# Two PSUM banks and 512-column products in the up projections of four FFNs

**Profile.** How to read it: one execution, slowest core, us unless ns; L and a number is a source line. 1 busy time by engine, 2 the same in 40 slices (tenths; PEclk the granted TensorE clock), 3 DMA queues, 4 the chain that set the end, 5 groups by cost and what they waited for, 6 DMA issues and landing times.

```text
span 2064.7 us, 36780 instructions
## 1 busy us (share of the span) xinstructions
PE 2051.9 (99%) x15426; PEld 1962.7 (95%) x15426; DVE 1678.1 (81%) x2490; ACT 1060.8 (51%) x1290; POOL 248.8 (12%) x176
## 2 busy tenths in 40 slices
PE   9999999999999999999999999999999999999998
PEld 9999999899999989979989999999988999989997
DVE  8888897888789788898996668677798996758775
ACT  6887354456755434355545445434346445445442
POOL 0212065000006500001201001100000300000110
PEclk9999999999999999999999999999999999999999
DMA  7553555554245455544554445545544554535543
GB/s 266 195 190 137 186 183 186 175 214 151 103 144 184 158 200 209 184 159 148 204 184 180 167 144 183 178 169 206 184 171 150 190 184 183 184 132 178 182 166 119
DMA packets 58292, 361.82 MB, mean 175 GB/s; under 512 B 6736, under 2 KB 9360, under 8 KB 21136
## 3 DMA queue, kind: packets, MB, share of 16 engines
q1 hardware_dynamic: 58128, 359.48, 49.3%
HBM read 358.37 MB, written 1.08 MB: 174 GB/s over the span
## 4 chain that ended last, share of the span: by engine, by line
PE 96%; DVE 2%; ACT 1%; issue 0%; DMA 0%; POOL 0%; SPq 0%; DVEq 0%; ACTq 0%
PE acc L637 68%; PE acc L646 11%; PE acc L636 7%; PE acc L768 1%; PE acc L766 1%; PE acc L767 1%; DVE w_lo L1196 1%; PE acc L971 1%; PE pA L1020 1%; ACT w_hi L2066 0%; DMA raw<-in_wide 0%; PE pC L814 0%; PE pB L1044 0%; PE pD L1131 0%; PE pB L1106 0%
## 5 line engine op out<-in xcount | busy, mean ns | idle before, releaser
L637 PE MATMUL acc<-in_both,w_hi 128*128 128x256 f32 x7408 | 1346.6, 285 | 2.8 <-issue 1.5
L637 PEld LDWEIGHTS acc<-in_both,w_hi 128*128 128x128 f32 x7408 | 1156.9, 192 | 8.1 <-issue 4.3
L637 PE MATMUL acc<-in_both,w_lo 128*128 128x256 f32 x4656 | 1147.8, 283 | 0.1
L1196 DVE TENSOR_TENSOR w_lo<-raw,w_hi 128x2048 fp32r<-128x2048 f32 (+1 forms) x349 | 757.9, 2174 | 134.7 <-ACT w_hi L2066 133.9
L637 PEld LDWEIGHTS acc<-in_both,w_lo 128*128 128x128 f32 x4656 | 831.6, 192 | 5.0 <-POOL in_both L2676 0.4
L2066 ACT CAST w_hi<-raw 128x2048 fp32r<-128x2048 f32 (+1 forms) x349 | 630.2, 1807 | 228.2 <-PE acc L637 142.9
L2676 POOL TENSOR_TENSOR in_both<-arena,in_both 128x256 fp32r<-128x256 f32 (+1 forms) x112 | 119.5, 1067 | 1206.9 <-ACT in_both L2528 508.3
L646 PE MATMUL acc<-in_both,w_hi 128*128 128x512 f32 x952 | 227.9, 392 | 0.0
L646 PEld LDWEIGHTS acc<-in_both,w_hi 128*128 128x128 f32 x952 | 175.5, 188 | 34.0
L1847 DVE SCALAR_TENSOR_TENSOR arena<-arena,cols 128x256 f32<-128x256 f32 x480 | 200.5, 490 | 0.0
L2686 POOL TENSOR_TENSOR arena<-arena 128x256 f32<-128x256 f32 x44 | 96.4, 2192 | 376.2 <-ACT arena L2349 376.2
(11 more groups left out here) (289 smaller groups left out, 1528.0 us busy)
## 6 DMA issues: line engine op xcount, KB each, us to landing
raw<-in_wide SPq DMA_DIRECT2D x285, 1024.0 KB, 4.8
raw<-in_narrow SPq DMA_DIRECT2D x64, 704.0 KB, 4.0
arena<-cs_rows SPq DMA_DIRECT2D x16, 256.0 KB, 4.8
arena<-in_mem SPq DMA_DIRECT2D x3, 1024.0 KB, 6.9
x<-in_x SPq DMA_DIRECT2D x4, 256.0 KB, 6.3
raw<-in_wide SPq DMA_DIRECT2D x2, 512.0 KB, 5.5
tables<-in_tables SPq DMA_DIRECT2D x1, 1024.0 KB, 16.8
arena<-cs_rows SPq DMA_DIRECT2D x16, 64.0 KB, 5.4
```

Source lines behind the costliest of these rows:

```text
L637: return mm(outs[m], w[:, k, at], moving[:, c, :], start=start, stop=stop)
L1196: tt(w_lo[g % RAW][:, 0:n], raw[g % RAW][:, 0:n], w_hi[g % HI][:, 0:n], ALU.subtract).then_inc(lo_ready, 1)
```

**Timings so far.**

| | before |
|---|---|
| median of 3 runs | 2067.23 us (2066.44 to 2067.92) |
| profiled execution, its own time | 2066.47 us |
| its span | 2064.7 us |
| granted TensorE clock, mean | 0.999 |
| TensorE busy | 2051.9 us, 99% |
| VectorE busy | 1678.1 us, 81% |
| ScalarE busy | 1060.8 us, 51% |
| GpSimd busy | 248.8 us, 12% |
| DMA queue of the weights | 359.48 MB, 49.3% of 16 engines |
| chain that ended last | TensorE 96%, VectorE 2%, ScalarE 1% |
| mean of one `w_lo` subtraction on VectorE (128x2048) | 2174 ns |
| mean of one cast on ScalarE (128x2048) | 1807 ns |
| first tap / later tap on VectorE in `up_a` | 499 / 476 ns |
| silu / copy to the high part on ScalarE | 415 / 407 ns |
| product / low part on GpSimd | 2192 / 1067 ns |

**Computes.**

```python
# kind up_a (first stack, two layers)
def _conv_ffn(h, w_up, conv_w, w_down):
    u = _causal_depthwise_conv(h @ w_up.astype(h.dtype), conv_w)
    gate, val = u[..., :FFN_DIM], u[..., FFN_DIM:]
    return (jax.nn.silu(gate) * val) @ w_down.astype(h.dtype)

# kind up_b (second stack, two layers)
def conv_ffn(h, w_up, ffn_dw_w, ffn_dw_b, w_down):
    val, gate = jnp.split(h @ w_up, 2, axis=-1)
    gate = causal_dwconv(gate, ffn_dw_w, ffn_dw_b)
    return (jax.nn.silu(gate) * val) @ w_down
```

**Modification.** In units 4 to 18 of each up projection (15 of 22, `TWO_FROM` to `TWO_TO`), gate and value get a bank each. The weights `w_hi` are multiplied with the 512 columns of `in_both` at once, which leaves hi by hi in the left half and hi by lo in the right half of a bank; `w_lo` by `in_hi` (256 columns) is added to the left half. The two pairs of banks alternate, and from unit 4 to the end a unit waits for the count g - 1 of `acc_free` where it waited for g - 3. ScalarE copies the right halves to SBUF, VectorE adds the left halves to the copies. In `up_a` ScalarE then makes the first tap of both sums and VectorE the later ones; in `up_b` VectorE makes all gate taps from the sum, and GpSimd does the product that VectorE did. The orders of VectorE's and ScalarE's work in the projection are written out by unit.

```diff
@@ -65,6 +65,7 @@
 
 
 EARLY = 3
+TWO_FROM, TWO_TO = 4, 19
 WARM = 20, 8, 2, 5
 
 
@@ -270,6 +271,7 @@
         mem0 = view(4096, DC, T)
 
         f_g, f_v, f_s, f_h = (view(512 * n, 2, T) for n in range(4))
+        f_b, f_a = view(4096, 2, 2, T), view(6144, 2, 2, T)
 
         kq_t = view(0, ATT_G * (ATT_KV + ATT_H), T)
         k_t, q_t = kq_t[:, 0:ATT_G * ATT_KV], kq_t[:, ATT_G * ATT_KV:]
@@ -400,6 +402,8 @@
         rrec_v = sem("rrec_v")
         rt_mm = sem("rt_mm")
         side_a = sem("side_a")
+        side_b = sem("side_b")
+        side_f, gate_sum, tap_f, val_taps = sem("side_f"), sem("gate_sum"), sem("tap_f"), sem("val_taps")
         gated_v = sem("gated_v")
 
         ln_sum = sem("ln_sum")
@@ -454,6 +458,11 @@
         def side_by_side(name, j, units):
 
             return name == "down" and j < units - 2 or name == "ssm_out" and 2 <= j < units - 1 or name == "ret_out"
+
+        def two_banks(seg, u):
+
+            pair = (seg.base + 3) % 4 // 2 ^ 1 ^ u % 2
+            return acc[2 * pair], acc[2 * pair + 1]
 
         def weights(g):
 
@@ -618,6 +627,8 @@
                     elif wide:
                         if j % 2 == 0:
                             pe.wait_ge(acc_free, u + (seg.base - 2))
+                    elif seg.name in ("up_a", "up_b") and j >= TWO_FROM:
+                        pe.wait_ge(acc_free, g - 1)
                     elif not pair and g >= 4:
                         pe.wait_ge(acc_free, u + (seg.base - 3))
                     hi, lo = (w[:, 0:nk * (4 if wide else tiles) * P].rearrange("p (k n) -> p k n", k=nk) for w in weights(g))
@@ -636,7 +647,22 @@
                             return mm(outs[m], moving[:, c, at], w[:, k, :], start=start, stop=stop)
                         return mm(outs[m], w[:, k, at], moving[:, c, :], start=start, stop=stop)
 
-                    if side_by_side(seg.name, j, seg.units):
+                    if seg.name in ("up_a", "up_b") and TWO_FROM <= j < TWO_TO:
+                        banks = two_banks(seg, j)
+
+                        def both_inputs(m, ks):
+                            for k in ks:
+                                ins = mm(banks[m][:], hi[:, k, m * P:(m + 1) * P], in_both[:, seg.chunk0 + k].rearrange("p a l -> p (a l)"),
+                                         start=k == 0, stop=k == nk - 1)
+                            return ins
+                        for m in range(2):
+                            both_inputs(m, range(1))
+                        for m in range(2):
+                            for k in range(nk):
+                                mm(banks[m][:, 0:T], lo[:, k, m * P:(m + 1) * P], in_hi[:, seg.chunk0 + k, :], start=False, stop=False)
+                        for m in range(2):
+                            last = both_inputs(m, range(1, nk))
+                    elif side_by_side(seg.name, j, seg.units):
                         begins, ends = not (pair and j % 2), not pair or j % 2 == 1
 
                         def both_parts(ks):
@@ -1645,10 +1671,13 @@
                     nth = 2 * layer
                     norm(f"ffn_norm{layer}", nth)
                     hid0 = made["hid"][layer]
-                    conv, name = f"ffn_conv{layer}", "up_a"
-
-                    def first(u, j, banks):
-                        r = j % 2
+                    conv, seg = f"ffn_conv{layer}", take("up_a")
+
+                    def first(u):
+                        r, banks = u % 2, banks_of(seg.base + u)
+                        if u < EARLY:
+                            dve.wait_ge(early_v, scaled_units(nth) + u + 1)
+                        dve.wait_ge(unit_done, seg.base + u + 1)
                         dve.wait_ge(gin_ready, u + (hid0 - 1))
                         a = taps3(f_g[:, r, :], banks[0], lambda t: wcol(conv, u * FFN_TAPS + t), None, conv_ready)
                         b = taps3(f_v[:, r, :], banks[1], lambda t: wcol(conv, u * FFN_TAPS + (FC * FFN_TAPS + t)), None, acc_free)
@@ -1660,7 +1689,39 @@
                                 E.settle(2 - n)
                             b(n)
 
-                    project(name, first, steps={v_order: 4}, nth=nth, behind=8)
+                    def halves_added(u):
+                        banks, f, n = two_banks(seg, u), f_a[:, u % 2], (TWO_TO - TWO_FROM) * layer + u - TWO_FROM
+                        dve.wait_ge(side_f, 2 * n + 1)
+                        tt(f[:, 0, :], f[:, 0, :], banks[0][:, 0:T], ALU.add).then_inc(gate_sum, 1)
+                        dve.wait_ge(side_f, 2 * n + 2)
+                        tt(f[:, 1, :], f[:, 1, :], banks[1][:, 0:T], ALU.add).then_inc(acc_free, 1)
+
+                    def later_taps(u):
+                        n = (TWO_TO - TWO_FROM) * layer + u - TWO_FROM
+                        a = taps3(f_g[:, u % 2, :], f_a[:, u % 2, 0], lambda t: wcol(conv, u * FFN_TAPS + t), None, conv_ready)
+                        b = taps3(f_v[:, u % 2, :], f_a[:, u % 2, 1], lambda t: wcol(conv, u * FFN_TAPS + (FC * FFN_TAPS + t)), None, val_taps)
+                        dve.wait_ge(tap_f, 2 * n + 1)
+                        a(1)
+                        dve.wait_ge(tap_f, 2 * n + 2)
+                        b(1)
+                        E.settle(1)
+                        a(2)
+                        E.settle()
+                        b(2)
+
+                    for u in range(TWO_FROM):
+                        first(u)
+                        if u == 1:
+                            scale_unit(seg, nth, 2)
+                        if u < 2:
+                            split(u + 4, seg, u + 4)
+                    for u in range(TWO_FROM, TWO_TO):
+                        halves_added(u)
+                        split(u + 2, seg, u + 2)
+                        later_taps(u)
+                    for u in range(TWO_TO, seg.units):
+                        split(u + 2, seg, u + 2)
+                        first(u)
                     E.passed(silu_ready, FC)
                     E.passed(inh_ready, FC)
                     if layer:
@@ -1677,19 +1738,53 @@
                     norm(f"f_norm{l}", 5 + 3 * l)
                     hid0 = made["hid"][2 + l]
 
-                    def first(u, j, banks):
-                        g = taps3(f_g[:, j % 2, :], banks[1], lambda t: wcol(f"f_conv{l}", u * FFN_TAPS + t),
+                    nth = 5 + 3 * l
+                    seg = take("up_b")
+
+                    def taps(u, gate):
+                        g = taps3(f_g[:, u % 2, :], gate, lambda t: wcol(f"f_conv{l}", u * FFN_TAPS + t),
                                   wcol(f"f_bias{l}", u), conv_ready)
                         for n in range(FFN_TAPS):
                             g(n)
                             if n < FFN_TAPS - 1:
                                 E.settle()
 
-                    def second(u, j, banks):
+                    def first(u):
+                        if u < EARLY:
+                            dve.wait_ge(early_v, scaled_units(nth) + u + 1)
+                        dve.wait_ge(unit_done, seg.base + u + 1)
+                        taps(u, banks_of(seg.base + u)[1])
+
+                    def second(u):
                         E.wait(silu_ready)
                         dve.wait_ge(gin_ready, u + (hid0 - 1))
-                        tt(f_h[:, j % 2, :], f_s[:, j % 2, :], banks[0], ALU.mult).then_inc(acc_free, 1)
-                    project("up_b", first, second, steps={v_order: 2, silu_ready: 1}, between=True, nth=5 + 3 * l, behind=8, at=7)
+                        tt(f_h[:, u % 2, :], f_s[:, u % 2, :], banks_of(seg.base + u)[0], ALU.mult).then_inc(acc_free, 1)
+
+                    def halves_added(u):
+                        banks, f = two_banks(seg, u), f_b[:, u % 2]
+                        for m in range(2):
+                            dve.wait_ge(side_b, 2 * ((TWO_TO - TWO_FROM) * l + u - TWO_FROM) + m + 1)
+                            ins = tt(f[:, m, :], f[:, m, :], banks[m][:, 0:T], ALU.add)
+                            E.mark(ins) if m == 0 else ins.then_inc(acc_free, 1)
+
+                    for u in range(TWO_FROM):
+                        first(u)
+                        if u == 1:
+                            scale_unit(seg, nth, 2)
+                        if u < TWO_FROM - 1:
+                            split(u + 4, seg, u + 4)
+                        second(u)
+                    for u in range(TWO_FROM, TWO_TO):
+                        halves_added(u)
+                        dve.wait_ge(acc_free, seg.base + u + 1)
+                        taps(u, f_b[:, u % 2, 1])
+                        E.passed(silu_ready, 1)
+                        split(u + 3, seg, u + 3)
+                    for u in range(TWO_TO, seg.units):
+                        first(u)
+                        if u < seg.units - 1:
+                            split(u + 3, seg, u + 3)
+                        second(u)
                     E.passed(inh_ready, FC)
                     if l + 1 < LAYERS2:
```

(99 more changed lines are left out.)

**Forecast.** The prediction took TensorE to bound the up projections: 2067.2 us before, less 11 us from shorter units, plus 29 us of TensorE standing ahead of unit 4, was given as 2085.5 us, with a range of 2077 to 2094 us.

**Effect.** Slower: a run takes 1.3% more time than it did.

The changed kernel took 2094.77 us (median of 4 runs, 2094.08 to 2094.99) against 2066.88 us before (median of 4 runs, the three of the table and one more): 27.9 us more, ratio 1.0134 with a 95% interval of 1.0121 to 1.0146. The profiled execution took 2094.99 us, with a span of 2093.2 us. The measured time is 0.8 us above the top of the range that was forecast (2077 to 2094 us) and 9.3 us above the number.

The account below looks back on a forecast made before the run.

Parts of the forecast that it names:

- TensorE bounds the up projections: Up projections: TensorE busy 99% of the span; units take 5.57 us instead of 5.76 us, 60 units saving about 11 us.
- Steady units hold that pace: Up projections' steady units: they should keep the 5.57 us pace, with VectorE near 5.1 us in `up_a`.
- ScalarE's round through GpSimd: In `up_a`: ScalarE's round through GpSimd's product comes to about 5.2 us, claimed as the tightest point.
- The wait ahead of unit 4: Start of each up projection: TensorE stands until unit 2 is freed, 2 x 5.9 + 2 x 8.7 = 29 us lost.
- The sum, 2067.2 - 11 + 29: Whole kernel: time before, less the shorter units' saving, plus the standing time at unit 4; forecast as 2085.5 us.
- The clause "at full clock": Up projections: TensorE is busy 99% of the span at full clock; a 256-column product takes 0.12 us.
- The other side: At unit 4: VectorE's lag is smaller or taken up, TensorE waits little, 2056.5 us; chance of faster 0.09.

**Why the prediction had the direction right and the size wrong.**

The main cause of the measured outcome is one wait. From unit 4 of each up projection TensorE may begin a unit only when the unit two before it has left its bank; before, it was the unit four before it. At that place VectorE is 6 to 9 us behind, because the norm's work, the scaling of the first three units and the `w_lo` subtractions between them stand ahead of the taps: in the first projection it was busy for all of the 6.1 us that TensorE stood, in the last for 7.67 of 8.70 us, the rest mostly waits for ScalarE's casts. TensorE stood 6.1, 7.1, 8.8 and 8.8 us ahead of the four units 4, and the granted clock fell to half during each wait, which cost another 8.5 to 9.3 us. With this wait alone put into the old kernel it took 2106.1 us instead of 2066.5 us: 39.6 us, of which the shorter units of the change give back about 11 us; the whole change lost 27.9 us.

- **TensorE bounds the up projections, and a two-bank unit takes 5.57 us instead of 5.76 us.** Right. In the changed kernel the starts of steady units are 5.57 us apart (277.38, 282.95 and 288.52 us). The saving is thus 0.19 us a unit and 11.4 us in all, where the prediction had 0.18 and 11 us. The price had been read from a unit of another projection with the same 16 products of 512 and 16 of 256 columns. With two banks from unit 8, where hardly any wait is left, the kernel took 2060.9 us against 2066.5 us.
- **Steady units hold that pace.** Right for TensorE, but with less room than was said. VectorE was put at 5.1 us in `up_a`. In the changed kernel it has about 5.5 us of work in each 5.57 us, since four later taps took 2.63 us together where they had taken 1.64 us (below). The tightest engine was VectorE and not ScalarE's round through GpSimd: ScalarE sat idle for 1.17 us ahead of its first copy in each unit.
- **The wait ahead of unit 4.** Right in cause and nearly in size: 29 us were forecast (2 x 5.9 + 2 x 8.7) and 30.8 us came. Its size was found from two places in the old trace, the end of unit 3 and the end of VectorE's work that frees unit 2. Most of the missing 1.6 us is in the second `up_a`, 7.1 us instead of 5.9 us: it was not read in the trace but taken to be as the first. The old trace had it: there unit 3 ended at 619.6 us and unit 2's last tap at 626.5 us, 6.9 us later.
- **The sum, 2067.2 - 11 + 29.** This is the step that failed: a term is missing. The prediction counted the microseconds in which TensorE stands and took all work behind them at full speed. In the changed kernel the granted clock went to 0.50 when TensorE had stood for 2.5 to 5 us, and it came back to 1.00 only when TensorE had worked again for 5.3, 4.8, 6.1 and 3.9 us, so that unit 4's products took up to twice as long. Read from how much later than at full clock the `w_lo` products of the unit behind began, this cost 2.4, 2.2, 2.9 and 1.8 us, 9.3 us in all. With the four waits filled by products that nothing reads, the clock stayed at 1.00 and the kernel took 2086.3 us instead of 2094.8 us: 8.5 us. Read from the same starts with the waits filled, instead of from the reckoned full speed, the cost is 8.8 us. (The terms as written add up to 2085.2 us and not to the 2085.5 us that were forecast; that slip of 0.3 us decides nothing.) The forecast of 2085.5 us is nearly the time of the kernel without this loss. The clause "at full clock" in the prediction was true of the kernel before, whose TensorE never stands in these stretches, and false of the kernel after. The Trainium skill, "TensorE: Matmul & The Clock Gate", section "What's actually happening", says "the default state is throttled, and activity releases the throttle"; the traces agree, with 0.50 during and behind each of the four waits and 1.00 where the waits are filled.
- **The other side: 2056.5 us if TensorE hardly waits.** The condition didn't hold for a start at unit 4, and no run here tested the time. The nearest is the start at unit 8, with 44 short units instead of 60 and 2.4 us of waits: 2060.9 us.

What stays open is small in time. The old kernel with the wait alone lost 39.6 us where 30.8 + 9.3 = 40.1 us would be expected, and the fill gave back 8.5 us where the starts of the two traces give 8.8 us; the runs of the filled kernel alone spread over 2.1 us. Why the clock fell sooner in one wait than in another, and came back after 3.9 us of work in one place and 6.1 us in another, is not shown.

**What to carry to other kernels.**

When a change makes buffers scarcer, don't ask only whether the steady state still keeps up; find the place where the consumer (here VectorE, which empties the banks) is most behind, and put the time at which the producer (TensorE) would now start beside the time at which the consumer frees the buffer there. A wait of TensorE of several microseconds cost more than its length: behind each wait of 6 to 9 us here another 1.8 to 2.9 us were lost to the half clock, and none behind a wait of 1.4 us, so add such a term per long wait, or begin the scarce scheme only where the lag has gone (unit 8 here turned 27.9 us lost into 5.6 us gained).

**What the hardware showed that was not expected.**

The clock fell while TensorE stood, not always after the same time. In the second `up_a` TensorE stood from 625.6 us, and the clock was 1.00 until 630 us and 0.83 over the next microsecond: it fell about 5 us into the wait. In the second `up_b` TensorE stood from 1911.6 us, and the clock was 0.54 in the window from 1914 us: it fell about 2.5 us into the wait. The longest wait, with 8.8 us, came with both the largest (2.9 us) and the smallest (1.8 us) loss behind it, so the loss does not follow the length of the wait; it went with the time that TensorE worked at 0.50 before the clock came back, 6.1 us and 3.9 us. These are the windows of the kernel after:
```profile
629.00:630.00 1.00, 0.00 (x0) 0.00 (x0) 1.00 (x1) 0.00 (x0) 1.00 (x1) 1.00 0.73 303
630.00:631.00 1.00, 0.00 (x0) 0.00 (x0) 1.00 (x4) 0.19 (x1) 0.78 (x1) 0.83 0.00 0
...
1913.00:1914.00 1.00, 0.00 (x0) 0.00 (x0) 1.00 (x1) 0.05 (x1) 0.00 (x0) 1.00 0.55 229
1914.00:1915.00 1.00, 0.00 (x0) 0.00 (x0) 1.00 (x2) 0.00 (x0) 0.00 (x0) 0.54 0.98 410
```

The later taps became slower when their input moved from PSUM to SBUF, but only where GpSimd worked beside them. Two views of the kernel after: the taps by their source (durations min/median/max in ns, first and last start), and the timeline of VectorE and GpSimd in the first two-bank unit of `up_a` 0 and the one behind it.
```profile
L1665 DVE SCALAR_TENSOR_TENSOR arena<-arena,cols x180: 470/484/969, 278.5 to 2008.1; 128x255 f32<-128x255 f32 x90, 128x254 f32<-128x254 f32 x90
L1665 DVE SCALAR_TENSOR_TENSOR arena<-acc,cols,arena x84: 468/474/484, 255.5 to 2024.3; 128x255 f32<-128x255 f32 x42, 128x254 f32<-128x254 f32 x42
```
```profile
278.49 1.66 DVE L1665 SCALAR_TENSOR_TENSOR arena<-arena,cols 128x255 f32<-128x255 f32 x4
...
284.06 2.63 DVE L1665 SCALAR_TENSOR_TENSOR arena<-arena,cols 128x255 f32<-128x255 f32 x4
...
282.94 1.80 POOL L2857 TENSOR_TENSOR arena<-arena 128x256 f32<-128x256 f32 x1 [11.29 <-ACT arena L2456]
285.26 0.75 POOL L2844 TENSOR_TENSOR in_both<-arena,in_both 128x256 fp32r<-128x256 f32 x1 [0.52 <-ACT in_both L2460]
```
A tap from a bank never took over 484 ns. A tap from SBUF took 470 ns at best and up to 969 ns. Four of them took 1.66 us at 278.49 us, with GpSimd idle (the 11.29 us ahead of its product at 282.94 us), and the next four, with the same form, 2.63 us while GpSimd had its product and its low part running. The Trainium skill, "SBUF — State Buffer", sections "SBUF: two separate sides" and "Who interferes with whom", says that VectorE and GpSimd share one pair of ports, held for a whole instruction, and that a VectorE operation with two SBUF inputs is among those that want it. The trace agrees with it: 1.66 us with GpSimd idle and 2.63 us beside it, and of the 180 taps from SBUF the 56 that took over 600 ns all ran for 0.67 us or more beside a GpSimd instruction, the other 124, none over 500 ns, for 0.17 us at most. That the ports are the cause is the page's account; no run here changed GpSimd's work alone.
